# Experts: the next block's rows are transposed before the up products instead of behind them

## The chip, the cores and the metric

The kernel runs on one core of one Trainium2 chip. The metric is the device time of one execution in microseconds, as the median of several runs; less is better. The profile is one execution of the program, recorded on that core.

## What is computed

One layer of an encoder on 1024 tokens of width 1024: a norm, a projection, two mixers (an S5 scan and a gated delta net), a residual, then a mixture of experts and a last norm. The change is in the experts. Each token goes to 2 of 32 experts; the tokens of an expert are put into blocks of 128 rows, and each block is computed with its expert's weights:

```python
def expert_block(args):
    xb, e = args
    hid = jax.nn.silu(xb @ w_gate[e]) * (xb @ w_up[e])
    return hid @ w_down[e]

y = lax.map(expert_block, (x_blocks, block_expert)).reshape(n_slots, d)
```

xb is 128 x 1024, w_gate and w_up are 1024 x 512, w_down is 512 x 1024, all in float32.

## The kernel before

The function experts() holds the stage. It is written by hand, engine by engine: each engine has a program of its own, and semaphores tie them together. Blocks are numbered from 0; block 0 is written out ahead of the loop, and the loop goes over the others in pairs (odd and even, since most buffers are doubled or stand in a ring of four), up to a count that is read at run time. The last pass of the loop has no products of gate and up, only what is left of the last block.

Every float32 matrix is taken as a rounded part (hi) and the rest (lo), and a product is made of three: hi by hi, lo by hi, hi by lo. For this,

- SP loads the six pieces of an expert's weights (two halves each of gate, up and down, 1 MB a piece) into raw buffers. It reloads a buffer when DVE has made the lo of it.
- ACT rounds a piece into w_hi (split, L3019). w_hi and w_lo are rings of four slots; the six pieces of a block go through them one after another, so a piece has to wait until PE is done with the piece four places ahead of it (semaphore piece_mm, raised when PE has done a piece). The second gate half of block b + 1 takes the slot of the second up half of block b.
- DVE makes w_lo of it (rest, L3098).
- POOL gathers the 128 rows of the next block into gathered (L2845), when the transposes of the block before are done.
- PE transposes the gathered rows by eight transposes into x_turned, a PSUM tile (turn_rows, L2898). ACT copies that, rounded, to gathered_T_hi (rows_out, L3012), and DVE makes gathered_T_lo (rows_rest, L3103). There is one buffer of each, so block b + 1 may only be written to them when the gate and up products of block b are done.
- PE multiplies: 24 products for gate, 24 for up (times_rows, L2908 to L2910, into gate_up_mm), 24 for down (times_down, L2943 to L2945, into down_mm). ACT makes silu of gate (L3023), DVE multiplies it by up to hidden (L3110), PE transposes hidden by four transposes (turn_hidden, L2919), and ACT and DVE split it (L3052, L3232).

The down products in the program of block b belong to block b - 1. In the order of PE's program a pass is: wait for gathered_T_lo, gate products, transposes of hidden, up products, wait for the gathered rows, transposes of the next block's rows, down products. In ACT's: the two halves of down, silu, hidden_T_hi, the two halves of the next gate, gathered_T_hi, the two halves of the next up, the copy of down_mm out to memory. In DVE's: w_lo of down, hidden_T_lo, w_lo of the next gate, hidden, gathered_T_lo, w_lo of the next up.

Of the kernel before, what the change touches and what calls it, by code (L numbers as in the profile page):

```python
# [2689 lines left out]
def experts(nc, core, c, a, kept, w_first, h_dram, y_dram, x1, out):  # L2690
# [44 lines left out]
    S = {n: core.sem("ex_" + n) for n in names}  # L2735
    ld = [core.sem(f"ex_ld{j}") for j in range(6)]
    gathered = [core.sem(f"ex_gathered{s}") for s in range(2)]
# [45 lines left out]
    def slot(s, j):  # L2783
        return (6 * s + j) % RING
# [9 lines left out]
    def odd_and_even(i):  # L2794

        return ((i * 2 + 1, 1), (i * 2 + 2, 0))

    with nc.Block() as block:
# [78 lines left out]
        def _(pe):  # L2877
# [18 lines left out]
            def turn_rows(s):  # L2896
                for k in range(KT):
                    mm = pe.transpose(x_ps[:, k // 4, (k % 4) * P:(k % 4 + 1) * P], xg[:, s, k:D:KT],  # L2898
                                      c["ident"][:])
                mm.then_inc(S["x_turned"], 1)  # L2900

            def times_rows(dst, s, j, lo_count, mark):
                pe.wait_ge(S["piece_lo"], lo_count)
                at = slot(s, j)
                for x in range(KT // 2):
                    k = (j % 2) * (KT // 2) + x
                    cols = slice(x * DE, x * DE + DE)
                    pe.matmul(dst, xT_hi[:, k, :], hi[:, at, cols], start=k == 0, stop=False)  # L2908
                    pe.matmul(dst, xT_hi[:, k, :], lo[:, at, cols], start=False, stop=False)  # L2909
                    mm = pe.matmul(dst, xT_lo[:, k, :], hi[:, at, cols], start=False, stop=k == KT - 1)  # L2910
                mm.then_inc(S["piece_mm"], 1)
                if mark:
                    pe.sem_inc(S[mark], 1)

            def turn_hidden(b):

                pe.wait_ge(S["hid"], b)
                for k in range(KD):
                    mm = pe.transpose(h_ps[:, k * P:(k + 1) * P], hid[:, k:DE:KD], c["ident"][:])  # L2919
                mm.then_inc(S["h_turned"], 1)  # L2920
# [42 lines left out]
            with pairs(pe, count) as i:  # L2963
                for b, s in odd_and_even(i):
                    with pe.If(b < count):
                        pe.wait_ge(S["xT_lo"], b + 1)
                        pe.wait_ge(S["silu"], b)
                        times_rows(g_ps, s, 0, b * 6 + 1, None)
                        times_rows(g_ps, s, 1, b * 6 + 2, None)
                        turn_hidden(b)  # L2970
                        times_rows(u_ps, s, 2, b * 6 + 3, None)
                        times_rows(u_ps, s, 3, b * 6 + 4, None)
                        pe.wait_ge(gathered[1 - s], i * 16 + 32)
                        turn_rows(1 - s)
                        times_down(b, s)
                    with pe.If(b == count):
                        pe.wait_ge(S["piece_mm"], b * 6)
                        pe.sem_inc(S["piece_mm"], 4)
                        turn_hidden(b)
                        pe.wait_ge(S["xT_lo"], b + 1)  # L2980
                        turn_picks()
                        times_down(b, s)
# [21 lines left out]
        @block.scalar  # L3004
        def _(act):
            act.sem_inc(S["y_out"], 1)
            for s in range(2):
                act.sem_inc(stored[s], 16)

            def rows_out(b):  # L3010
                act.wait_ge(S["x_turned"], b + 1)
                act.activation(xT_hi[:].rearrange("p k n -> p (k n)"), x_ps[:].rearrange("p a n -> p (a n)"),  # L3012
                               ACT.Copy).then_inc(S["xT_hi"], 1)

            def split(s, j, loaded, mm_count):
                act.wait_ge(ld[j], loaded)
                if mm_count is not None:
                    act.wait_ge(S["piece_mm"], mm_count)
                act.activation(hi[:, slot(s, j), :], flat(j), ACT.Copy).then_inc(S["piece_hi"], 1)  # L3019

            def silu(mm_count):
                act.wait_ge(S["piece_mm"], mm_count)
                act.activation(sg[:], g_ps, ACT.Silu).then_inc(S["silu"], 1)  # L3023

            act.activation(kept["group"][:], kept["group"][:], ACT.Exp).then_inc(S["gates"], 1)
            act.wait_ge(S["small"], 1)
            act.activation(kept["top"][:, 1], kept["top"][:, 1], ACT.Exp).then_inc(S["gates"], 1)
            for j in range(2):
                split(0, j, 16, None)
            rows_out(0)  # L3030
            for j in (2, 3):
                split(0, j, 16, None)
            silu(2)
            act.wait_ge(S["piece_hi"], 4)
            act.sem_inc(S["piece_hi"], 2)
            split(1, 0, 32, 3)
            split(1, 1, 32, 4)
            rows_out(1)
            split(1, 2, 32, 5)
            split(1, 3, 32, 6)  # L3040
            act.wait_ge(S["tables"], 3)
            count = act.value_load(rt["count"][0:1, 0:1], min_val=NEXP, max_val=MAXB)
            with pairs(act, count) as i:
                for b, s in odd_and_even(i):
                    with act.If(b < count):
                        for j in (4, 5):
                            split(s, j, b * 16, b * 6 + (j - 3))
                        act.wait_ge(S["hid"], b)
                        silu(b * 6 + 2)
                    with act.If(b < count + 1):  # L3050
                        act.wait_ge(S["h_turned"], b)
                        act.activation(hT_hi[:].rearrange("p k n -> p (k n)"), h_ps[:], ACT.Copy  # L3052
                                       ).then_inc(S["hT_hi"], 1)
                    with act.If(b + 1 < count):
                        split(1 - s, 0, b * 16 + 32, b * 6 + 3)
                        split(1 - s, 1, b * 16 + 32, b * 6 + 4)
                    with act.If(b < count):
                        rows_out(b + 1)
                    with act.If(b + 1 < count):
                        split(1 - s, 2, b * 16 + 32, b * 6 + 5)  # L3060
                        split(1 - s, 3, b * 16 + 32, b * 6 + 6)
                    with act.If(b + 1 == count):
                        act.wait_ge(S["piece_hi"], b * 6 + 6)
                        act.sem_inc(S["piece_hi"], 4)
                        for j in (4, 5):
                            split(1 - s, j, b * 16 + 16, b * 6 + (j - 1))
                    with act.If(b == count):
                        act.wait_ge(S["picked_mm"], 1)
                        act.activation(pick[:].rearrange("p t n -> p (t n)"), x_ps[:].rearrange("p a n -> p (a n)"),
                                       ACT.Copy).then_inc(S["picked"], 1)  # L3070
                        act.wait_ge(S["piece_mm"], b * 6 + 6)
                        act.activation(y_last[:], y_ps[:].rearrange("p a n -> p (a n)"), ACT.Copy
                                       ).then_inc(S["last"], 1)
                    with act.If(b < count):
                        act.wait_ge(S["piece_mm"], b * 6 + 6)
                        act.wait_ge(stored[1 - s], i * 16 + 16)
                        act.activation(y[:, 1 - s, :], y_ps[:].rearrange("p a n -> p (a n)"), ACT.Copy
                                       ).then_inc(S["y_out"], 1)
                        act.wait_ge(S["y_out"], b + 1)
                        act.dma_start(y_blocks[bass.ds(b - 1, 1)].rearrange("o p d -> p (o d)"), y[:, 1 - s, :]  # L3080
                                      ).then_inc(stored[1 - s], 16)
            act.activation(sg[:, 0:1], c["ones"][:, 0:1], ACT.Sqrt)
            for t in range(TT):
                act.wait_ge(S["add"], 2 * (t + 1))
                if t:
                    act.wait_ge(S["sq"], t)
                act.activation(sq, x1[:, t, :], ACT.Square, accum_out=st[:, 0, t:t + 1]).then_inc(S["sq"], 1)
                act.wait_ge(S["ms"], t + 1)
                act.activation(st[:, 2, t:t + 1], st[:, 1, t:t + 1], ACT.Sqrt).then_inc(S["rt"], 1)  # L3089
# [261 lines left out]
```

## Time and profile before

| | us |
|---|---|
| median of 3 runs | 1426.55 |
| lowest and highest run | 1425.6, 1429.34 |
| the profiled execution, its own time | 1429.69 |
| its span, from the first to the last instruction | 1428.0 |

| engine | busy us | share of the span |
|---|---|---|
| PE, products | 1321.2 | 93% |
| PEld, weight loads of PE | 1115.0 | 78% |
| DVE | 1093.4 | 77% |
| ACT | 861.3 | 60% |
| POOL | 413.8 | 29% |

The span has several stages; the expert blocks take the last two fifths of it, from about 766 us to 1375 us, and what follows is the sum over the experts and the last norm. Shares of the whole span say little on one stage, so the stage is read by itself. In the rows further down a duration is that of the instruction by the profile, the ends of products are modelled, and the products overlap: what matters for PE is the distance from start to start. Bracketed idle time is that of the engine just before the instruction, with what ended it.

### The profile page before, as it was taken

What the parts mean: (1) busy time and instruction counts of PE and PEld (TensorE: products, weight loads), DVE (VectorE), ACT (ScalarE), POOL (GpSimd) and SP (SyncE); (2) the same over time, 40 slices, a digit from 0 to 9 for tenths busy, and PEclk for the clock granted to TensorE, in tenths of its full rate; (3) what the DMA queues carried; (4) which work ended last, traced back from release to release, by engine and by line L of the source; (5) the groups of instructions that cost most, each with busy time, mean ns of one, the idle gap of its engine ahead of it and who ended that gap; (6) DMA issues with size and microseconds to landing.
All of it is one profiled execution on the core that took longest, in us unless ns stands there. A gap on an engine that the chain in (4) does not pass through costs nothing. (4 is left out here: it accounts for less than half of the span.)

```text
span 1428.0 us, 25159 instructions
## 1 busy us (share of the span) xinstructions
PE 1321.2 (93%) x8518; PEld 1115.0 (78%) x8518; DVE 1093.4 (77%) x1510; ACT 861.3 (60%) x1162; POOL 413.8 (29%) x473
## 2 busy tenths in 40 slices
PE   4999999978898879999998899999999999999984
PEld 4999778867887878668887788888888888888851
DVE  5895697775778758545667888888888888888837
ACT  7473345565566464552214777777777777777722
POOL 6020089008666737312101111111111111111140
PEclk9999999988999989999998999999999999999997
DMA  9174988412234139811016999999999999999773
GB/s 269 48 227 146 271 249 238 113 41 51 47 94 128 26 118 337 317 43 78 31 45 232 363 404 418 407 415 409 409 414 409 411 410 414 407 410 412 317 280 157
DMA packets 154825, 357.51 MB, mean 250 GB/s; under 512 B 43999, under 2 KB 100603, under 8 KB 127483
## 3 DMA queue, kind: packets, MB, share of 16 engines
q1 hardware_dynamic: 131899, 297.04, 55.8%
q0 software_dynamic: 14976, 40.43, 8.3%
q10 hardware_dynamic: 7872, 19.01, 3.4%
q8 instruction: 48, 0.79, 0.2%
q14 instruction: 30, 0.25, 0.1%
HBM read 287.64 MB, written 68.78 MB: 250 GB/s over the span
## 5 line engine op out<-in xcount | busy, mean ns | idle before, releaser
L2908 PE MATMUL gate_up_mm<-w_hi,gathered_T_hi 128*128 128x512 f32 x528 | 212.3, 402 | 7.7 <-DVE gathered_T_lo L3103 7.7
L2910 PE MATMUL gate_up_mm<-w_hi,gathered_T_lo 128*128 128x512 f32 x528 | 208.0, 394 | 0.0
L2909 PE MATMUL gate_up_mm<-w_lo,gathered_T_hi 128*128 128x512 f32 x528 | 207.7, 393 | 0.0
L3098 DVE TENSOR_TENSOR w_lo<-w_down,w_hi 128x2048 fp32r<-128x2048 f32 x66 | 148.5, 2289 | 54.0 <-ACT w_hi L3019 54.0
L2842 POOL COPY gather_idx<-upto_pair 128x1 int32 (+1 forms) x34 | 13.1, 385 | 510.8 <-PE x_turned L2898 470.9
L3098 DVE TENSOR_TENSOR w_lo<-first_w_gate,w_hi 128x2048 fp32r<-128x2048 f32 x66 | 150.7, 2289 | 9.5 <-ACT w_hi L3019 8.0
L3019 ACT ACTIVATE w_hi<-w_up 128x2048 fp32r<-128x2048 f32 x66 | 126.6, 1919 | 50.6 <-PE down_mm L2945 50.1
L3098 DVE TENSOR_TENSOR w_lo<-w_up,w_hi 128x2048 fp32r<-128x2048 f32 x66 | 150.6, 2287 | 4.0
L3019 ACT ACTIVATE w_hi<-w_down 128x2048 fp32r<-128x2048 f32 x66 | 125.0, 1918 | 41.2 <-issue 20.8
L3019 ACT ACTIVATE w_hi<-first_w_gate 128x2048 fp32r<-128x2048 f32 x66 | 127.0, 1925 | 32.4 <-PE gate_up_mm L2910 31.6
L2908 PEld LDWEIGHTS gate_up_mm<-w_hi,gathered_T_hi 128*128 128x128 f32 x528 | 100.4, 190 | 34.0 <-issue 12.8
L2910 PEld LDWEIGHTS gate_up_mm<-w_hi,gathered_T_lo 128*128 128x128 f32 x528 | 100.0, 189 | 21.8
L2909 PEld LDWEIGHTS gate_up_mm<-w_lo,gathered_T_hi 128*128 128x128 f32 x528 | 100.3, 190 | 19.4
L2943 PE MATMUL down_mm<-w_hi,hidden_T_hi 128*128 128x512 f32 x264 | 105.7, 401 | 0.0
L2945 PE MATMUL down_mm<-w_hi,hidden_T_lo 128*128 128x512 f32 x264 | 103.1, 391 | 0.0
L2944 PE MATMUL down_mm<-w_lo,hidden_T_hi 128*128 128x512 f32 x264 | 103.0, 390 | 0.0
L2845 POOL DMA_INDIRECT gathered<-h_rows,gather_idx x34 | 77.5, 2279 | 27.0 <-POOL gather_idx L2842 27.0
L335 PE MATMUL proj_ps<-hT_hi,w_split 128*128 128x512 f32 x192 | 77.5, 403 | 0.0
L336 PE MATMUL proj_ps<-hT_lo,w_split 128*128 128x512 f32 x192 | 75.9, 395 | 0.0
L337 PE MATMUL proj_ps<-hT_hi,w_split 128*128 128x512 f32 x192 | 75.9, 395 | 0.0
L1766 POOL DMA_DIRECT2D s_rows_dram<-kv_rows x128 | 65.0, 517 | 9.4 <-DVE kv_rows L1983 9.4
L335 PE MATMUL proj_ps<-w_pieces,hT_hi 128*128 128x264 f32 (+1 forms) x176 | 59.1, 336 | 1.5 <-DVE w_pieces L674 1.5
(522 smaller groups left out, 3100.9 us busy)
## 6 DMA issues: line engine op xcount, KB each, us to landing
w_up<-in_expert_w_up SPq DMA_DIRECT2D x66, 1024.0 KB, 8.5
w_down<-in_expert_w_down SPq DMA_DIRECT2D x66, 1024.0 KB
first_w_gate<-in_expert_w_gate SPq DMA_DIRECT2D x64, 1024.0 KB, 7.6
expert_rows_dram<-ones SPq DMA_DIRECT2D x32, 512.0 KB, 6.8
expert_rows_dram<-expert_out ACTq DMA_DIRECT2D x32, 512.0 KB, 8.5
x<-s_rows_dram SPq DMA_DIRECT2D x9, 1184.0 KB, 6.9
s_rows<-s_rows_dram SPq DMA_DIRECT2D x7, 1184.0 KB, 7.5
w_raw<-in_w_in SPq DMA_DIRECT2D x12, 512.0 KB, 5.2
```

Source lines behind the costliest of these rows:

```text
L335: pe.matmul(dst, left(0), right(0), start=k == 0, stop=False)
L336: pe.matmul(dst, left(0), right(1), start=False, stop=False)
L337: return pe.matmul(dst, left(1), right(0), start=False, stop=k == KT - 1)
L2845: pool.indirect_dma_start(out=xg[:, s, :], out_offset=None, in_=h_dram, in_offset=bass.IndirectOffsetOnAxis(ap=idx[:, s:s + 1], axis=0)).t ...
L2908: pe.matmul(dst, xT_hi[:, k, :], hi[:, at, cols], start=k == 0, stop=False)
L2909: pe.matmul(dst, xT_hi[:, k, :], lo[:, at, cols], start=False, stop=False)
L2910: mm = pe.matmul(dst, xT_lo[:, k, :], hi[:, at, cols], start=False, stop=k == KT - 1)
L2943: pe.matmul(dst, hT_hi[:, k, :], hi[:, at, cols], start=k == 0, stop=False)
L2944: pe.matmul(dst, hT_hi[:, k, :], lo[:, at, cols], start=False, stop=False)
L2945: mm = pe.matmul(dst, hT_lo[:, k, :], hi[:, at, cols], start=False, stop=k == KD - 1)
L3019: act.activation(hi[:, slot(s, j), :], flat(j), ACT.Copy).then_inc(S["piece_hi"], 1)
L3098: dve.tensor_tensor(lo[:, at, :], flat(j), hi[:, at, :].bitcast(F32), ALU.subtract).then_inc(S["piece_lo"], 1)
```

## The change

PE: the wait for the gathered rows and the eight transposes of them are moved from behind the up products to ahead of them, right behind the four transposes of hidden. ACT: before it copies the transposed rows to gathered_T_hi, it waits for the up products, which still read the old content.

```diff
@@ tensor @@
                         times_rows(g_ps, s, 0, b * 6 + 1, None)
                         times_rows(g_ps, s, 1, b * 6 + 2, None)
                         turn_hidden(b)
+                        pe.wait_ge(gathered[1 - s], i * 16 + 32)
+                        turn_rows(1 - s)
                         times_rows(u_ps, s, 2, b * 6 + 3, None)
                         times_rows(u_ps, s, 3, b * 6 + 4, None)
-                        pe.wait_ge(gathered[1 - s], i * 16 + 32)
-                        turn_rows(1 - s)
                         times_down(b, s)
@@ scalar @@
                         split(1 - s, 0, b * 16 + 32, b * 6 + 3)
                         split(1 - s, 1, b * 16 + 32, b * 6 + 4)
                     with act.If(b < count):
+                        act.wait_ge(S["piece_mm"], b * 6 + 4)
                         rows_out(b + 1)
```

On PE, in the first half of the loop, the place behind the gate products (+ is the changed program, - the one before, ISA is the wait for the gathered rows, REGISTER_ALU a step that computes the count of the next wait):

```order
 L2910 MATMUL gate_up_mm<-w_hi,gathered_T_lo 128x512
 L2919 MATMUL h_turned_ps<-ident,hidden 128x128 x4
+L2971 ISA
+L2898 MATMUL x_turned<-ident,gathered 128x128 x8
 L2903 REGISTER_ALU
 L2908 MATMUL gate_up_mm<-w_hi,gathered_T_hi 128x512
```

The transposes of the rows have come to stand in one group with those of hidden. On PE again, the place between the last up product and the first down product:

```order
 L2909 MATMUL gate_up_mm<-w_lo,gathered_T_hi 128x512
 L2910 MATMUL gate_up_mm<-w_hi,gathered_T_lo 128x512
-L2973 ISA
-L2898 MATMUL x_turned<-ident,gathered 128x128 x8
 L2936 REGISTER_ALU
 L2943 MATMUL down_mm<-w_hi,hidden_T_hi 128x512
```

Up and down products now follow each other directly. The second half of the loop has the same two places. On ACT, behind the two halves of the next gate (L3011 computes the count of the wait for the transposes):

```order
 L3057 COMPARE_AND_BRANCH
+L3058 ISA
 L3011 REGISTER_ALU
 L3012 ACTIVATE gathered_T_hi<-x_turned 128x1024
 L3057 UNCONDITIONAL_BRANCH
```

One wait is added and nothing is moved. On DVE, POOL and SP the order is the same as before.

## Rows read from the trace of the kernel before

**Rows 1.** Page, costliest groups: count, busy us, mean ns, idle before and its releaser
```profile
L2908 PE MATMUL gate_up_mm<-w_hi,gathered_T_hi 128*128 128x512 f32 x528 | 212.3, 402 | 7.7 <-DVE gathered_T_lo L3103 7.7
```

**Rows 2.** Busy time by stretch: PE, PEld, DVE, ACT, POOL, clock, DMA share, GB/s
```profile
850.00:1300.00 450.00, 450.00 (x2118) 373.19 (x2117) 397.34 (x227) 358.01 (x252) 66.54 (x50) 1.00 1.01 411
```

**Rows 3.** Waits from 800 to 1350 us: us in all, times, longest
```profile
DVE w_lo L3098 <- ACT w_hi L3019: 56.8, 51, 2.2
ACT w_hi L3019 <- PE down_mm L2945: 50.1, 62, 0.8
ACT w_hi L3019 <- PE gate_up_mm L2910: 33.0, 53, 0.8
```

**Rows 4.** Order in time, PE around the transposes of hidden: start us, duration us
```profile
905.50 0.63 PE L2919 MATMUL h_turned_ps<-ident,hidden 128*128 128x128 f32 x4
905.89 0.48 PE L2908 MATMUL gate_up_mm<-w_hi,gathered_T_hi 128*128 128x512 f32 x1
906.21 0.40 PE L2909 MATMUL gate_up_mm<-w_lo,gathered_T_hi 128*128 128x512 f32 x1
```

**Rows 5.** Order in time, PE from the last up product to down
```profile
911.23 0.40 PE L2910 MATMUL gate_up_mm<-w_hi,gathered_T_lo 128*128 128x512 f32 x1
911.47 1.05 PE L2898 MATMUL x_turned<-ident,gathered 128*128 128x128 f32 x8
912.28 0.48 PE L2943 MATMUL down_mm<-w_hi,hidden_T_hi 128*128 128x512 f32 x1
912.60 0.39 PE L2944 MATMUL down_mm<-w_lo,hidden_T_hi 128*128 128x512 f32 x1
```

**Rows 6.** Order in time, PE at the gate's start of two blocks in a row
```profile
899.97 0.43 PE L2908 MATMUL gate_up_mm<-w_hi,gathered_T_hi 128*128 128x512 f32 x1
...
917.61 0.39 PE L2945 MATMUL down_mm<-w_hi,hidden_T_lo 128*128 128x512 f32 x1
917.83 0.44 PE L2908 MATMUL gate_up_mm<-w_hi,gathered_T_hi 128*128 128x512 f32 x1
918.11 0.40 PE L2909 MATMUL gate_up_mm<-w_lo,gathered_T_hi 128*128 128x512 f32 x1
```

**Rows 7.** Order in time, DVE in the same block
```profile
906.28 4.49 DVE L3098 TENSOR_TENSOR w_lo<-w_down,w_hi 128x2048 fp32r<-128x2048 f32 x2 [1.86 <-ACT w_hi L3019]
...
911.29 4.63 DVE L3098 TENSOR_TENSOR w_lo<-first_w_gate,w_hi 128x2048 fp32r<-128x2048 f32 x2
915.83 0.68 DVE L3110 TENSOR_TENSOR hidden<-silu_gate,gate_up_mm 128x512 f32<-128x512 f32 x1
916.43 1.22 DVE L3103 TENSOR_TENSOR gathered_T_lo<-x_turned,gathered_T_hi 128x1024 fp32r<-128x1024 f32 x1
```

**Rows 8.** Order in time, ACT in the same block
```profile
911.67 1.92 ACT L3019 ACTIVATE w_hi<-first_w_gate 128x2048 fp32r<-128x2048 f32 x1 [0.79 <-PE gate_up_mm L2910]
913.49 1.01 ACT L3012 ACTIVATE gathered_T_hi<-x_turned 128x1024 fp32r<-128x1024 f32 x1
915.31 1.92 ACT L3019 ACTIVATE w_hi<-w_up 128x2048 fp32r<-128x2048 f32 x1 [0.81 <-PE down_mm L2945]
```

**Rows 9.** Order in time, DVE and then PE at an earlier gate's start
```profile
845.01 1.22 DVE L3103 TENSOR_TENSOR gathered_T_lo<-x_turned,gathered_T_hi 128x1024 fp32r<-128x1024 f32 x1
...
846.05 0.39 PE L2945 MATMUL down_mm<-w_hi,hidden_T_lo 128*128 128x512 f32 x1
846.36 0.49 PE L2908 MATMUL gate_up_mm<-w_hi,gathered_T_hi 128*128 128x512 f32 x1
846.69 0.40 PE L2909 MATMUL gate_up_mm<-w_lo,gathered_T_hi 128*128 128x512 f32 x1
```

**Rows 10.** The gather: its issue on POOL in time; all issues, median us to landing
```profile
914.41 2.36 POOL L2845 DMA_INDIRECT gathered<-h_rows,gather_idx  x1 [0.79 <-POOL gather_idx L2842]
...
gathered<-h_rows,gather_idx POOLq DMA_INDIRECT x34, 9.8
```

**Rows 11.** Busy time by stretch, columns as in rows 2
```profile
585.00:615.00 30.00, 26.09 (x131) 15.03 (x130) 17.36 (x44) 21.52 (x32) 2.96 (x4) 1.00 0.59 193
790.50:793.20 2.70, 2.70 (x7) 2.12 (x8) 2.70 (x2) 0.00 (x0) 0.00 (x0) 0.50 0.91 294
```

## Prediction

> **What bounds the kernel now.** I read the whole-stage view first, then the waits, then the order in time around one block. From about 800 us to 1350 us only the expert blocks run. Over 450 us of it PE is busy for 450.00 us, DVE for 397 and ACT for 358, the granted clock is 1.00 (2.4 GHz) and the DMA share 1.01 at 411 GB/s [rows 2]. So two resources look full. The list of waits decides between them: ACT, the engine that takes the loaded weights first, waits in this stretch for products of PE (50.1 and 33.0 us in all, 62 and 53 times) to free a slot of the ring, and DVE waits for ACT [rows 3]; no wait of ACT or PE on a load stands there. PE sets the pace and the loads keep up.
>
> One block takes 17.86 us, from the first gate product at 899.97 to that of the next block at 917.83 [rows 6]. 528 products of the first kind at 16 a block [rows 1] are 33 blocks, numbered 0 to 32; from the gate of block 1 to that of block 32 there are 31 such periods, and the change is in each of them.
>
> The reader should see one thing more, that the page alone hides. PE waits for DVE's gathered_T_lo only 7.7 us in the whole run [rows 1], which is outside this stage, so that wait seems harmless. Its clearance is not. Call U the start of the last up product, 911.23 [rows 5]. From there a chain runs that PE's work is not part of:
> - ACT may round the second half of the next gate weights only when the up products have let go of their slot. It starts at 911.67, after 0.79 us of idling for exactly that, and takes 1.92 [rows 8].
> - DVE makes w_lo of that half (two such take 4.63 from 911.29), then hidden from 915.83 (0.68), then gathered_T_lo from 916.43 (1.22), which ends at 917.65 [rows 7]. DVE does them in this order by its program.
>
> So gathered_T_lo is there at U + 6.42. The next gate product needs it. How fast PE answers is seen in a block where DVE was later: gathered_T_lo ended at 845.01 + 1.22 = 846.23 and the gate product began at 846.36, 0.13 later, where PE's own pace (a product every 0.23) would have let it begin at 846.28 [rows 9]. The chain thus allows a gate product at U + 6.55. PE's own work (transposes of the rows, then 24 down products) brings it there at U + 6.60 [rows 5, 6]. The two paths end within 0.05 us of each other.
>
> **What the change does to each path.** Nothing is added or removed on PE, only eight transposes are moved from behind U to ahead of it.
>
> Behind U, PE's path loses them. The group takes 911.47 to 912.60, less one ordinary step of 0.23, so 0.90 us [rows 5]. PE would be ready for the gate at U + 5.70. The chain over ACT and DVE does not shorten: it starts with the same last up product, its four instructions follow one another without a hole, and the changed order moves none of them. The rows' ACT copy (1.01 from 913.49) already ends near 914.5, nearly two us before DVE takes it up [rows 7, 8], so having the transposed rows sooner gives nothing. PE now waits until U + 6.55. Behind U the saving is 6.60 - 6.55 = 0.05 us, not 0.90.
>
> Ahead of U, the eight transposes come on top in full. Nothing covers them, since PE is never idle there. What does one group of twelve cost instead of four and eight? The four take 905.50 to 906.21 less 0.23, so 0.48 [rows 4]; eight take 0.90; the four more cost 0.42, which leaves 0.06 fixed per group. Joining saves that 0.06 at best, and nothing if it isn't a cost of the switch but of the scatter of starts. So 0.84 to 0.90; I take 0.84, since both groups show the same long first step into the products (0.32 from 905.89 to 906.21 and from 912.28 to 912.60) [rows 4, 5].
>
> A restart costs something too. After a wait the first gate product takes 0.33 to the second (846.36 to 846.69), without one 0.28 (917.83 to 918.11) [rows 6, 9]: 0.05 more, now in each block. It may be there or not: 0 to 0.05, and I take 0.05.
>
> Sum per period: +0.84 - 0.05 + 0.05 = **+0.84 us**; ends +0.79 and +0.90. A period becomes 18.70 us. Times 31: +26.0 us, ends +24.5 and +27.9. The last block has no chain of this length behind it and block 0 is not touched; together they move the end by under 0.1.
>
> **The other moved things.**
> - The added ACT wait for the up products: ACT has waited for the same count one instruction earlier, for the gate half, so it's met when it comes. Behind it stand the rows' copy and the rounding of up, which begins 0.81 us after the copy for PE anyway [rows 8]. Cost nothing. If it weren't met, the copy still has those two us of room before DVE wants it.
> - The wait for the gathered rows stands now ahead of the up products, with the transposes, up and down queued behind it. The gather is issued by POOL 914.41 - 911.47 = 2.9 us after the transposes start and lands 9.8 after its issue, 12.7 in all [rows 5, 10], against 18.7 from one group of transposes to the next. Both ends move together, so 5 us of room stay. The gather now meets the loads of w_down instead of those of the gate; the same bytes over a longer period are 411 x 17.86 / 18.70 = 393 GB/s, so the DMA gets easier.
> - DVE's and ACT's other work hangs on the end of the down products. That now comes 0.85 us before the next gate instead of right at it, so all of it moves ahead by that against the gate. DVE had 1.86 us of idle per block ahead of w_down [rows 7]; it doesn't become the bound by its load (88% of 17.86 us [rows 2], so 15.8 of 18.7).
>
> Against the profiled run of 1429.69 us (span 1428.0) this gives 1455.7 and a span of 1454.0. The profiled run lies 3.1 above the median of the runs; on the median the forecast is 1426.55 + 26.0 = **1452.6 us**, 1.8% slower.
>
> **The rivals.**
> 1. *The chain follows PE.* If the path over ACT and DVE could close up by the 0.85 us that PE gains behind U, only the joined group would be left: 31 x 0.06 = 1.9 us less, 1424.7, which is no change that can be measured (0.3%, some 4.3 us, is the least a measurement of this kernel tells from none). The point at which it decides is gathered_T_lo ending at U + 5.57. For it: in this block DVE had just finished the first gate half when ACT delivered the second, so DVE's own queue might be part of the length, and this queue gets room. Against it: ACT's 1.92, then 2.29, 0.68 and 1.22 of DVE fill the 6.42 from ACT's start at U + 0.44 almost to the hundredth [rows 7, 8]; room ahead of it shortens nothing. Chance 0.05.
> 2. *The loads are the bound.* The DMA share stands at 1.01 all through [rows 2]. If the weights only arrived just in time, 7.3 MB a block at 411 GB/s would be the 17.86 us, any order on PE would fit in, and the time would stay 1426.6. Against it: no wait for a load in the list [rows 3], and PE steps at an even 0.23 us. Chance 0.04. The Trainium skill (Perfetto Trace Analysis, Roofline) puts the practical ceiling of a single core at about 120% of its HBM share, or some 435 GB/s, which 411 is close to; by that page this rival would be stronger than by the list of waits; no run here shows that ceiling.
> 3. *The idle gap costs clock.* PE gets a hole of some 0.85 us in each period where it had none. At half clock seven products start in 2.70 us, one in 0.39 or more against 0.23 [rows 11, 5]; a stretch of ten such products would add about 2 us, and one in every period 31 x 2 = 62 us: 1514. Against it: between 585 and 615 us PE is idle for 3.9 of 30 us in several pieces and the granted clock stays at 1.00 [rows 11]. Chance 0.03. The Trainium skill (TensorE: Matmul & The Clock Gate, A second HAM failure mode: psum-queue depth-cycling) tells of a kernel whose clock swung because PE paused briefly and often between groups of products; that is this shape of gap, and it speaks against the change. The trace here speaks for the clock to stay.
> 4. *More is late than the chain*: the gather, now beside other loads, lands more than 5 us later, or loads slip, and the period grows by another 0.2 us or more: from 1459 up. Chance 0.04.
> 5. *It doesn't do what it says.* The order of the changed program shows the transposes ahead of the up products in both halves of the loop, so I leave nothing for this.
>
> **How the numbers follow.** The forecast, the chain binds in every period, has 0.84: 1452.6, by its terms 1451.0 to 1454.5, and by the scatter of the runs shown (1425.6 to 1429.3) some 2 to 3 us around those. The range is 1447 to 1457; it leaves out rivals 1 to 4 and little of the forecast. Slower by over 0.3%: 0.84 + 0.03 + 0.04 = 0.91; within 0.3%: rivals 1 and 2, 0.09, of which I set 0.01 aside for a chain so much shorter that it turns into a gain: 0.08, and faster 0.01.
>
> **What the profile after would show.** PE's gate products wait for gathered_T_lo about 0.7 us per block (from the last down product's start at U + 5.48 and its 0.39 to U + 6.55), 31 times, some 21 us on top of the 7.7; it is a new row of PE among the waits of the stage. Gate to gate 18.70 us. U at 12.15 us after the gate's start instead of 11.26. From U to the end of gathered_T_lo 6.42 as before. The groups of four and eight become twelve transposes in a row, 1.32 us with their start. DMA about 393 GB/s with idle time in it, clock 1.00. ACT's wait for the up products ahead of the gate's second half as long as before or longer. I am wrong if gate to gate is under 18 us (then see whether U to gathered_T_lo has shrunk), if PE's new wait names a load or the gather, or if the granted clock of the stage is below 1.

## The result and the profile after

The changed kernel takes 1450.1 us as a median (1448.67 to 1455.14) against 1426.07 us for the kernel before, timed beside it: a ratio of 1.0176, interval 1.0156 to 1.0196. It is slower, by some 24 us.

The order in time of PE around the same places, in the changed kernel (start us, duration us, engine, line, what, count; in brackets the idle time ahead and who ended it):

```profile
909.71 0.49 PE L2908 MATMUL gate_up_mm<-w_hi,gathered_T_hi 128*128 128x512 f32 x1 [0.71 <-DVE gathered_T_lo L3104]
...
915.28 0.63 PE L2919 MATMUL h_turned_ps<-ident,hidden 128*128 128x128 f32 x4
915.75 1.06 PE L2898 MATMUL x_turned<-ident,gathered 128*128 128x128 f32 x8
916.57 0.48 PE L2908 MATMUL gate_up_mm<-w_hi,gathered_T_hi 128*128 128x512 f32 x1
...
921.90 0.39 PE L2910 MATMUL gate_up_mm<-w_hi,gathered_T_lo 128*128 128x512 f32 x1
922.12 0.39 PE L2943 MATMUL down_mm<-w_hi,hidden_T_hi 128*128 128x512 f32 x1
...
927.34 0.39 PE L2945 MATMUL down_mm<-w_hi,hidden_T_lo 128*128 128x512 f32 x1
928.44 0.49 PE L2908 MATMUL gate_up_mm<-w_hi,gathered_T_hi 128*128 128x512 f32 x1 [0.71 <-DVE gathered_T_lo L3104]
928.77 0.40 PE L2909 MATMUL gate_up_mm<-w_lo,gathered_T_hi 128*128 128x512 f32 x1
```

The twelve transposes stand in a row ahead of the up products, and the down products start one ordinary step after the last up product (921.90 to 922.12). What stands at the end is new: PE goes idle for 0.71 us and DVE's gathered_T_lo ends the idling. In [rows 6] the same place had no gap. The last up product starts 12.19 us after the gate's first (909.71 to 921.90), in the kernel before 11.26 [rows 5, 6].

DVE and then ACT at the same time:

```profile
921.56 2.29 DVE L3099 TENSOR_TENSOR w_lo<-first_w_gate,w_hi 128x2048 fp32r<-128x2048 f32 x1 [1.23 <-ACT w_hi L3019]
924.28 2.29 DVE L3099 TENSOR_TENSOR w_lo<-first_w_gate,w_hi 128x2048 fp32r<-128x2048 f32 x1 [0.42 <-ACT w_hi L3019]
926.49 0.68 DVE L3111 TENSOR_TENSOR hidden<-silu_gate,gate_up_mm 128x512 f32<-128x512 f32 x1
927.08 1.22 DVE L3104 TENSOR_TENSOR gathered_T_lo<-x_turned,gathered_T_hi 128x1024 fp32r<-128x1024 f32 x1
...
922.32 1.92 ACT L3019 ACTIVATE w_hi<-first_w_gate 128x2048 fp32r<-128x2048 f32 x1 [0.80 <-PE gate_up_mm L2910]
924.15 1.00 ACT L3012 ACTIVATE gathered_T_hi<-x_turned 128x1024 fp32r<-128x1024 f32 x1
```

This is the chain of [rows 7, 8], link for link: ACT starts 0.42 us after the last up product's start (U), and gathered_T_lo ends at 928.30, U + 6.40. It has not moved against U, though the rows it works on lie transposed in PSUM since before the up products. DVE now idles 1.23 and 0.42 us ahead of the two gate halves, so its own queue isn't what makes the chain long.

Busy time by stretch, columns as in [rows 2], then one row of the list of waits from 800 to 1375 us, then the page's row that answers to [rows 1]:

```profile
850.00:1300.00 450.00, 432.87 (x2020) 356.22 (x2019) 382.02 (x217) 341.53 (x242) 73.70 (x48) 1.00 0.99 392
...
PE gate_up_mm L2908 <- DVE gathered_T_lo L3104: 21.4, 30, 0.7
...
L2908 PE MATMUL gate_up_mm<-w_hi,gathered_T_hi 128*128 128x512 f32 x528 | 213.7, 405 | 30.1 <-DVE gathered_T_lo L3104 30.1
```

PE, busy for all of 450 us before, is now idle for 17; the clock stays at 1.00; the DMA carries 392 GB/s instead of 411. PE's wait for gathered_T_lo is 30.1 us instead of 7.7. (The 7.7 of the kernel before are two waits ahead of blocks 0 and 1, 1.8 and 5.9 us, before the even periods begin.)

The mean of 30 periods, read from the first and the last gate start of the stage, before and after:

```profile
810.57 0.43 PE L2908 MATMUL gate_up_mm<-w_hi,gathered_T_hi 128*128 128x512 f32 x1
1346.82 0.44 PE L2908 MATMUL gate_up_mm<-w_hi,gathered_T_hi 128*128 128x512 f32 x1
```
```profile
816.06 0.49 PE L2908 MATMUL gate_up_mm<-w_hi,gathered_T_hi 128*128 128x512 f32 x1 [0.72 <-DVE gathered_T_lo L3104]
1377.93 0.49 PE L2908 MATMUL gate_up_mm<-w_hi,gathered_T_hi 128*128 128x512 f32 x1 [0.72 <-DVE gathered_T_lo L3104]
```

That is 17.875 us before and 18.729 after, 0.854 more, and 31 x 0.854 = 26.5 us. The spans of the two traces differ by 25.4 us, but not only for that reason: the changed one comes 5.5 us later to the first of these starts (810.57 and 816.06), and what follows the last down product, where nothing was changed, takes 47.5 us in it and 53.2 in the trace before. Executions scatter by several us in the stages around this one. In the ten traces of this document the stretch behind the last down product takes 47.0 to 47.8 us in nine and 53.2 in the trace before, and the first of the gate starts above lies between 809.0 and 819.6 us. So below the experiments are compared by their period in the stage first and by their time second.

### The profile page after: what moved, and what is told of

Its sections match the earlier page's. It is cut to its first block and busy times, and to the rows that moved or that the text cites. A ratio compares the mean times of both kernels' runs of the same rounds, so it can differ in the third digit from the quotient of the medians.

```text
span 1453.4 us, 25191 instructions
## 1 busy us (share of the span) xinstructions
PE 1326.2 (91%) x8518; PEld 1116.9 (77%) x8518; DVE 1097.9 (76%) x1510; ACT 861.4 (59%) x1162; POOL 427.5 (29%) x473
## 5 line engine op out<-in xcount | busy, mean ns | idle before, releaser
L2908 PE MATMUL gate_up_mm<-w_hi,gathered_T_hi 128*128 128x512 f32 x528 | 213.7, 405 | 30.1 <-DVE gathered_T_lo L3104 30.1
L2842 POOL COPY gather_idx<-upto_pair 128x1 int32 (+1 forms) x34 | 68.4, 2012 | 518.3 <-PE x_turned L2898 478.3
L335 PE MATMUL proj_ps<-w_pieces,hT_hi 128*128 128x264 f32 (+1 forms) x176 | 59.1, 336 | 1.5 <-DVE w_pieces L674 1.5
L336 PE MATMUL proj_ps<-w_pieces,hT_hi 128*128 128x264 f32 (+1 forms) x176 | 58.0, 329 | 0.0
```

What stands on the lines that cost most here:

```text
L335: pe.matmul(dst, left(0), right(0), start=k == 0, stop=False)
L336: pe.matmul(dst, left(0), right(1), start=False, stop=False)
L2842: pool.tensor_copy(idx[:, s:s + 1], rt["slot_tok"][:, bass.ds(column, 1)]).then_inc(S["idx"], 1)
```

## Experiments

Theory: the chain over ACT and DVE that starts with the last up product sets the gate's start; in the kernel before, it left the gate's first product 0.05 us of clearance. Rivals: PE's work alone counts (wherever the transposes stand), the added wait costs, the loads or the clock took the time. All periods are means over 30 blocks, found as above. Times are medians; the kernel before took 1425.06 us beside e1, e2, e3 and e8 and 1425.25 us beside e4 to e7.

| kernel | edit | period us | last up start after gate start | gate start after U | time us | ratio to before, interval |
|---|---|---|---|---|---|---|
| before | | 17.875 | 11.27 | 6.60 | 1426.07 | |
| changed | | 18.729 | 12.19 | 6.54 | 1450.1 | 1.0176, 1.0156 to 1.0196 |
| e1 | changed, chain cut | 17.727 | 12.06 | 5.67 | 1420.31 | 0.9970, 0.9950 to 0.9990 |
| e2 | before, chain cut | 17.780 | 11.18 | 6.60 | 1422.94 | 0.9976, 0.9956 to 0.9995 |
| e3 | changed, hidden taken forward | 18.213 | 12.19 | 6.02 | 1435.93 | 1.0079, 1.0054 to 1.0104 |
| e8 | before, ACT's wait alone | 17.871 | 11.25 | 6.60 | 1426.11 | 0.9996, 0.9974 to 1.0017 |
| e4 | before, one link more | 18.449 | 11.31 | 7.14 | 1440.88 | 1.0105, 1.0083 to 1.0126 |
| e5 | changed, one link more | 19.325 | 12.18 | 7.14 | 1471.0 | 1.0314, 1.0292 to 1.0337 |
| e6 | before, four transposes | 17.861 | 11.31 | 6.55 | 1425.85 | 1.0012, 0.9993 to 1.0031 |
| e7 | changed, four transposes | 18.298 | 11.75 | 6.54 | 1435.68 | 1.0076, 1.0050 to 1.0101 |

(The three columns in the middle are a mean and two medians, so they add up to within 0.02. The ratio is the one on record with its interval; it differs from the quotient of the two medians by up to 0.1%.)

### e8: the wait alone

```diff
 (kernel before, scalar)
                     with act.If(b < count):
+                        act.wait_ge(S["piece_mm"], b * 6 + 4)
                         rows_out(b + 1)
```

> The kernel before with only the added wait of ACT for the up products. Theory: it is met when it comes, nothing changes, 1426 within 2 us, a period of 17.87 us. Rival (the wait costs ACT time that shows): a longer period, in the same direction as the change.

Period and time are those of the kernel before, so the wait is met when it comes. It is met in the changed kernel too: there the rows' copy starts at 924.15, as the rounding ahead of it ends (922.32 + 1.92). The whole loss belongs to the moved transposes.

### e6 and e7: the same four transposes left out, behind U and ahead of it

```diff
 (both kernels, tensor)
-            def turn_rows(s):
-                for k in range(KT):
+            def turn_rows(s, n=KT):
+                for k in range(n):
...
-                        turn_rows(1 - s)
+                        turn_rows(1 - s, KT // 2)
```

> The kernel before, whose loop does only the first four of the eight transposes of the rows (four are left out, the other half of the tile keeps old content). Theory: 4 x 0.11 = 0.44 us are taken from PE behind U, but the chain allows the gate only 0.05 us sooner: 0.05 a period, less the 0.05 of the restart, so no change, 1425 to 1427, and PE waits 0.4 us in each block. Rival (PE's work is all that counts): 0.44 x 31 = 14 us less, 1412.

> The changed kernel with the same four transposes left out. Theory: ahead of U they count in full, 0.44 x 31 = 14 us less than the changed kernel, about 1436, 18.29 a period. Rival (PE waits anyway, so its work doesn't count): no change, 1450.

Behind U, in the kernel before, four transposes less save 0.01 us a period and nothing in the time. PE is ready sooner and waits instead, where before it did not. (Both e6 and e7 leave half of the rows untransposed, so they compute something else; they serve for the time alone.) The gate's start in e6:

```profile
918.05 0.49 PE L2908 MATMUL gate_up_mm<-w_hi,gathered_T_hi 128*128 128x512 f32 x1 [0.22 <-DVE gathered_T_lo L3103]
```

The idle time is 0.22 us in the profile, where 0.4 was expected. From start to start the last down product and the gate's first stand 0.61 apart instead of 0.23, so the wait is 0.38 long; the profile lets the last product last 0.39, and only what is left counts as idle.

Ahead of U, in the changed kernel, the same four save 0.431 us a period; 31 times that is 13.4 us, and the time falls by 14.4. That PE's work counts alike at both places is refuted: it was free of charge at the old place up to the chain's length and is paid for in full at the new one.

### e4 and e5: one link more in the chain

```diff
 (both kernels, vector)
+    spare = core.sb("spare", [P, DE])
...
                     with dve.If(b < count):
+                        dve.wait_ge(S["piece_mm"], b * 6 + 4)
+                        dve.wait_ge(S["silu"], b + 1)
+                        dve.tensor_tensor(spare[:], sg[:], u_ps, ALU.mult)
                         hidden(b, b * 6 + 4)
```

> The kernel before with one more DVE instruction of hidden's form in the chain (silu times up into a spare tile, ahead of hidden, waiting for the same). Theory: the chain has 0.05 us of clearance there, so of the 0.60 to 0.68 us that the instruction adds 0.55 to 0.63 show, plus 0.05 for the restart: 17.87 + 0.6 to 0.7 = 18.5 a period, 19 to 21 us in all, 1445 to 1447, and PE waits for gathered_T_lo in each block. Rival (the chain has real room in the kernel before, and the change lost its time elsewhere): no change, 1426.

> The changed kernel with the same extra DVE instruction in the chain. Theory: the chain binds already, so all of it shows: 0.60 to 0.68 x 31 = 19 to 21 us on the changed kernel, 1469 to 1471, 18.73 + 0.62 = 19.35 a period. Rival (PE or the loads bind in the changed kernel): less than 10 us.

DVE in e4, with the link put in, and the gate's start that follows it:

```profile
917.24 2.29 DVE L3099 TENSOR_TENSOR w_lo<-first_w_gate,w_hi 128x2048 fp32r<-128x2048 f32 x1 [0.43 <-ACT w_hi L3020]
919.45 0.68 DVE L3242 TENSOR_TENSOR spare<-silu_gate,gate_up_mm 128x512 f32<-128x512 f32 x1
920.05 0.68 DVE L3111 TENSOR_TENSOR hidden<-silu_gate,gate_up_mm 128x512 f32<-128x512 f32 x1
920.65 1.22 DVE L3104 TENSOR_TENSOR gathered_T_lo<-x_turned,gathered_T_hi 128x1024 fp32r<-128x1024 f32 x1
...
922.00 0.49 PE L2909 MATMUL gate_up_mm<-w_hi,gathered_T_hi 128*128 128x512 f32 x1 [0.38 <-DVE gathered_T_lo L3104]
```

From start to start the link is 0.60 us. In the changed kernel all of it shows: 0.596 a period. In the kernel before 0.574 shows. Had the chain real room there, nothing would. This is the direct sign that the kernel before stood at the edge: its PE showed no gap, and still an instruction on DVE of 0.60 us costs it 0.57. The time of e4 rose by 15.6 us, less than the 19 to 21 that I gave. The periods account for 31 x 0.574 = 17.8: the link is 0.60 and not up to 0.68, since the instructions overlap by 0.08; the clearance takes 0.06 off it and the restart adds 0.04. The other 2.2 us lie outside the periods, where the scatter is of that size. e5's time is 20.9 us over that of the changed kernel, timed apart, and lies in the range given, but its periods account for only 31 x 0.596 = 18.5, so that agreement is in part luck.

### e3: one link out of the chain

```diff
 (changed kernel, vector)
                     with dve.If(b + 1 < count):
                         rest(1 - s, 0, b * 6 + 7)
-                        rest(1 - s, 1, b * 6 + 8)
                     with dve.If(b < count):
                         hidden(b, b * 6 + 4)
+                    with dve.If(b + 1 < count):
+                        rest(1 - s, 1, b * 6 + 8)
+                    with dve.If(b < count):
                         rows_rest(b + 1)
```

> The changed kernel with one link taken out of the chain: DVE does hidden before the w_lo of the second gate half instead of behind it; gathered_T_lo stays behind. All work is kept. Theory: hidden's 0.6 us fall out of the chain, gathered_T_lo ends at U + 5.8 and the gate starts at U + 5.95 where PE's own work would allow U + 5.67: a period of 18.15 us, 0.58 x 31 = 18 us less than the changed kernel, about 1432; PE still waits 0.3 us a block. Rival (not this chain): no change against the changed kernel, 1450.

The period falls by 0.516 us, 16 us in all, where 18 was expected; the time is 14 below the changed kernel instead of 18. The direction is the theory's, the miss has its place in the trace. DVE, and below it ACT:

```profile
914.53 2.29 DVE L3099 TENSOR_TENSOR w_lo<-first_w_gate,w_hi 128x2048 fp32r<-128x2048 f32 x1 [0.78 <-ACT w_hi L3019]
916.74 0.68 DVE L3111 TENSOR_TENSOR hidden<-silu_gate,gate_up_mm 128x512 f32<-128x512 f32 x1
917.34 2.28 DVE L3099 TENSOR_TENSOR w_lo<-first_w_gate,w_hi 128x2048 fp32r<-128x2048 f32 x1
919.54 1.22 DVE L3104 TENSOR_TENSOR gathered_T_lo<-x_turned,gathered_T_hi 128x1024 fp32r<-128x1024 f32 x1
...
915.29 1.93 ACT L3019 ACTIVATE w_hi<-first_w_gate 128x2048 fp32r<-128x2048 f32 x1 [0.79 <-PE gate_up_mm L2910]
```

ACT has the second gate half rounded at 917.22, but DVE takes it at 917.34, since hidden could start only when w_lo of the first half was done. I had put hidden right behind U; it stands 1.9 us behind it. That takes back 0.1 us of the link.

### e1 and e2: the chain cut, with and without the change

```diff
 (both kernels; scalar)
                     with act.If(b + 1 < count):
                         split(1 - s, 0, b * 16 + 32, b * 6 + 3)
-                        split(1 - s, 1, b * 16 + 32, b * 6 + 4)
                     with act.If(b < count):
...
                         rows_out(b + 1)
                     with act.If(b + 1 < count):
+                        split(1 - s, 1, b * 16 + 32, b * 6 + 4)
                         split(1 - s, 2, b * 16 + 32, b * 6 + 5)
 (both kernels; vector)
                     with dve.If(b + 1 < count):
                         rest(1 - s, 0, b * 6 + 7)
-                        rest(1 - s, 1, b * 6 + 8)
                     with dve.If(b < count):
                         hidden(b, b * 6 + 4)
                         rows_rest(b + 1)
                     with dve.If(b + 1 < count):
+                        rest(1 - s, 1, b * 6 + 8)
                         rest(1 - s, 2, b * 6 + 9)
```

> The changed kernel, with the chain cut short: ACT copies the transposed rows before it rounds the second half of the next gate weights, and DVE does hidden and gathered_T_lo before the w_lo of that half. All work is kept. Theory (the chain from the last up product over ACT and DVE holds the gate back): gathered_T_lo is there some 3 us after the last up product's start (U) instead of 6.4, the second gate half some 5.7 us after U and so well before its own use, PE is never idle in the stage, and a period is 12.1 ahead of U plus 5.7 behind it, 17.8 us instead of 18.73: 0.93 x 31 = 29 us less than the changed kernel; against the kernel before 1 to 3 us less (0.06 at most per period for the joined group, and the few blocks in which DVE was late), 1423 to 1426. Rival (the transposes cost more at their new place, or loads or the clock took the time): it stays near the changed kernel, 1445 or more.

> The kernel before, with the same two orders on ACT and DVE: the transposes of the rows stay behind the up products. Theory: there PE's own work already set the pace, the chain being 0.05 us shorter, so taking the chain away gives only the few blocks in which DVE was late (0.1 to 0.2 us each, three of them): 1425 to 1426.5, no change. The difference to e1 is what joining the two groups is worth by itself: 0 to 0.06 us per period, 0 to 2 us. Rival (the chain and PE work on each other's pace in the kernel before): several us less than before.

All work is kept; the second gate half goes behind one neighbour on ACT and behind two on DVE. DVE in e1, PE at the gate's start, and the stage:

```profile
913.06 0.68 DVE L3111 TENSOR_TENSOR hidden<-silu_gate,gate_up_mm 128x512 f32<-128x512 f32 x1
913.66 1.22 DVE L3104 TENSOR_TENSOR gathered_T_lo<-x_turned,gathered_T_hi 128x1024 fp32r<-128x1024 f32 x1
914.79 2.28 DVE L3099 TENSOR_TENSOR w_lo<-first_w_gate,w_hi 128x2048 fp32r<-128x2048 f32 x1
...
916.62 0.39 PE L2945 MATMUL down_mm<-w_hi,hidden_T_lo 128*128 128x512 f32 x1
916.85 0.39 PE L2908 MATMUL gate_up_mm<-w_hi,gathered_T_hi 128*128 128x512 f32 x1
917.08 0.39 PE L2909 MATMUL gate_up_mm<-w_lo,gathered_T_hi 128*128 128x512 f32 x1
...
850.00:1300.00 450.00, 450.00 (x2137) 378.45 (x2136) 398.23 (x229) 358.56 (x255) 72.78 (x52) 1.00 1.01 414
```

gathered_T_lo ends at 914.88, two us before the gate's start (3.69 us behind U as a median; I expected some 3, but hidden has to wait for the w_lo of the first half). PE has no gap, and a period is 17.727 us, 1.00 less than in the changed kernel. The changed order of PE by itself was never slow: its transposes cost what they cost anywhere. It lost the time because the work that had covered the chain was taken from behind U. The same run answers the rival of the loads: with less time per block the DMA moves 414 GB/s, more than the 411 of [rows 2], without holding PE up. Where its ceiling lies no run shows. And the order of the change is now worth something: e1 is faster than the kernel before, by 0.3% (0.1 to 0.5), and has the shortest period and time of all kernels run here.

e2 tells how much of that is the joined group. Its period is 17.780, so joining saves 0.053 us a block, 1.6 us in all; the difference of the two times, 2.6 us, is not resolved by their intervals.

e2 also shows a miss of mine. I expected no change against the kernel before, and got 0.095 us a period less, 2.9 us, with an interval of the ratio that just excludes 1. Three late blocks make up 0.01 of it. The rest was in every block: in the kernel before the step from the first gate product to the second is 0.277 us (median), in e1 and e2 0.227, and the next few steps are some ns longer as well. The weight load (PEld) of the gate's first product tells why. The kernel before [product at 917.83, rows 6], then e2 with its product:

```profile
917.77 0.19 PEld L2908 LDWEIGHTS gate_up_mm<-w_hi,gathered_T_hi 128*128 128x128 f32 x1 [0.20 <-issue]
...
915.50 0.19 PEld L2908 LDWEIGHTS gate_up_mm<-w_hi,gathered_T_hi 128*128 128x128 f32 x1
915.72 0.39 PE L2908 MATMUL gate_up_mm<-w_hi,gathered_T_hi 128*128 128x512 f32 x1
```

In e2 the load starts 0.22 us ahead of its product. In the kernel before it starts only 0.06 ahead (median), and 0.125 us behind the end of gathered_T_lo (0.125 to 0.126 in all 31 blocks, the same as in the changed kernel). So gathered_T_lo came in time for the product but too late for its weights to be loaded ahead. The kernel before already waited for the chain in every block and paid 0.087 us for it (11.267 against 11.180 ahead of U), under a heading of zero waits.

## Why the prediction was right, and where it was off

The forecast was 1452.6 us, 26.0 more than before; measured were 24.0 more, and in the stage 26.5 (31 x 0.854).

- *PE sets the pace, loads keep up*: right. e1 moves more bytes per second than any other run without waiting.
- *A chain over ACT and DVE from the last up product with 0.05 us of clearance*: right for the length. It is 6.41 us to the end of gathered_T_lo in both kernels, the gate follows 0.13 later (6.54; I had 6.55), and e4 shows that the clearance was next to nothing. It was clearance of the product alone: the load of its weights was late in every block already, which I did not see.
- *Behind U only 0.05 of 0.90 us is saved*: measured 0.056 (6.599 to 6.543). e6 shows why: less work there only makes PE wait.
- *Ahead of U the transposes count in full, 0.84, and 0.05 for the restart*: 0.918 in all (11.267 to 12.185), 0.03 more than the 0.89 I added. e1 and e2, where nothing waits, separate the two: 12.06 - 11.18 = 0.88 for the transposes, inside my 0.84 to 0.90 but above the value taken. The joined group saves 0.053 us over the whole period, close to the 0.06 of the sum. The restart costs 0.125 us (12.185 against e1's 12.06), not 0.05, because I measured it against a kernel that already paid 0.087 for its late weight load (11.267 against e2's 11.18). The difference, 0.04, is what enters the sum. So the transposes were taken 0.04 too low and the restart 0.01 too high, and the errors partly cancel. Measured, the terms give 0.918 - 0.056 = 0.862; the means give 0.854, since the mean before holds the three late blocks.
- *The added wait is free*: shown by e8.
- *The gather keeps its room*: right. It lands about 13 us after its transposes start (915.75, issue at 920.57, 8.4 to landing) out of 18.7. The parts were off: the issue comes 4.8 us behind the transposes and not 2.9, for the reason in the last section, and the landing takes 8.4 and not 9.8. PE shows no wait for it.
- *The time*: 2.5 us under the forecast of 1452.6 (24.0 more instead of 26.0), within its range; the stage is 0.5 over it. The scatter around the stage moves a median of so few runs by as much.
- *The rivals*: the chain did not follow PE (6.41 both times, with DVE idle ahead of it); the loads are not the bound; 0.7 us of idling in each period, and 1.31 us in e5, left the granted clock of the stage at 1.00. The Trainium skill (TensorE: Matmul & The Clock Gate, A second HAM failure mode: psum-queue depth-cycling), which the prediction set beside this rival, tells of a kernel whose clock swung because PE paused briefly between groups of products. The trace does not agree for this kernel: pauses of this size, one in each period, cost no clock. The price of this rival was put too high: ten products at 0.39 instead of 0.23 us are 1.6 us more and not 2, so 50 us in all and not 62.

## What to carry to other kernels

Before work is moved along the busiest engine, look for chains on the other engines that start and end on it, and compare their lengths with the work it does in between: work inside such a bracket is free as long as the chain is longer, and outside it is paid in full. An engine without gaps may stand within hundredths of a us of a wait, or wait already with its weight loads; reading both paths to the same instruction from one common start tells it, the list of waits doesn't. And if one wants to advance a step, the order in the queues of the engines that take its result has to be changed with it: here the two swaps were worth 1.00 us a block in the changed kernel, and the move without them cost 0.85. The swaps were most of the gain: alone, in the kernel before, they gave 0.095, and the move on top of them 0.053.

## What the runs showed of the hardware that was not expected

A wait that is met just in time is not free, though the profile puts down no idle time of PE for it: the load of the first product's weights started 0.06 us ahead of the product instead of 0.22, the second of the gate products came 0.277 us after the first instead of 0.227, and ahead of U the block took 0.087 us more. After a real wait the step is 0.331 us and the whole about 0.125 us.

POOL's copy of the gather's indices, one column of 128 numbers, took 0.28 us in the block of [rows 10], where the issue follows it, and 2.15 in the changed kernel. Its medians over the stage are 0.18 and 2.16 us. POOL in the changed kernel and DVE beside it, then the same two in e2:

```profile
917.62 2.15 POOL L2842 COPY gather_idx<-upto_pair 128x1 int32 x1 [14.81 <-PE x_turned L2898]
...
915.15 4.58 DVE L3099 TENSOR_TENSOR w_lo<-w_down,w_hi 128x2048 fp32r<-128x2048 f32 x2 [1.18 <-ACT w_hi L3019]
...
928.98 0.18 POOL L2842 COPY gather_idx<-upto_pair 128x1 int32 x1 [15.62 <-PE x_turned L2898]
...
928.79 0.68 DVE L3110 TENSOR_TENSOR hidden<-silu_gate,gate_up_mm 128x512 f32<-128x512 f32 x1
```

The copy ends at 919.77 and DVE's second w_lo at 919.73. That is no chance: of the 298 such copies between 795 and 1340 us in the ten traces, 203 took more than 0.20 us, and each of them ends 0.04 to 0.05 us behind the end of a w_lo. Of the 95 short ones (0.18 to 0.19 us) 93 run beside no w_lo, and the other two lie across the border between one w_lo and the next. So the copy is held until the w_lo that runs beside it ends. Two inputs of DVE are not enough for it: beside hidden, which has one of its two in PSUM, 16 copies of e2 took 0.18 us, and w_lo has both in SBUF. Whether that is the reason no run shows. It cost nothing here, since the gather has 5 us of room, and it would count where a gather is the last to come.
